# Strassen's scheme for 21 pairs of weight blocks in the front stage of a hybrid encoder layer

### What is the reference?

```
p = einsum('btd,de->bte', rmsnorm(x), w_in) + b_in
b_c, c_c, h_c, z_c, q, k, v, z_s, g_c, g_s = split(p)
y_c = silu(z_c) * (b_c * short_conv(c_c * h_c))      # depthwise, 3 taps
y_s = silu(z_s) * stick_breaking(q, k, v)            # per head
m   = sigmoid(g_c) * (y_c @ w_conv_o) + sigmoid(g_s) * (y_s @ w_sb_o)
out = x + m @ w_o
```

### What was edited?

Two weight blocks that multiply the same input are taken as one 2 x 2 problem: the contraction is cut in two halves of 4 slices (`H`), the two blocks are the two halves of the output rows, and the tokens are cut in two halves of 580 columns (`HALF`, from column `J0` = 14, padded with 6 columns of zeros to `XW`). Strassen's scheme (in Winograd's form, with its sums) needs seven products of half size instead of eight. Each of the seven products, `A11, S1, S2, A12, S3, S4, A22`, is two chunks of 290 columns x 4 slices x 3 = 24 matmuls.

- **Pairs.** (C, h) and (B, z_c) of conv blocks 1 to 7 are 14 pairs (`CONV_PAIRS`); (g_c, g_s) of gate blocks 0 to 6 are 7 pairs. Conv block 0 stays as it was, but its chunk with the meta tokens has 386 columns.
- **Sums of x.** T1 to T4 are made once, of 4 x 580 columns each, during conv block 0: 8 VectorE instructions for each of 4 slices (`x_sums`), and a split into high and low parts, 16 ScalarE and 16 GpSimd instructions.
- **Sums of weights.** For each pair VectorE makes S1 to S4 (4 instructions of 512 elements). Seven operands of 512 elements are split, each by one ScalarE and one GpSimd instruction, where four of the size before (1024) were split by two of each.
- **Joining.** Each product lies in a pair of PSUM banks, all eight banks are in use. ScalarE copies A11 and S1 out (`copies`), VectorE joins the other five (`join`) and does two more additions from SBUF to SBUF.
- **Order.** y_c of each block goes to DRAM and comes back before the "co" products. At the end stand g_c of block 7, eight "co" products in a row, and g_s of block 7 (`FINAL`), 10 products of the form before. The wait of the gate stage for the last y_c is gone; the 8 transposes of the conv state move behind the first product of `FINAL`. The masks that GpSimd makes for attention move behind the splits of the pairs.

```diff
+        def pair(p, first=False):
+            for slot in range(PRODUCTS):
+                pe.wait_ge(rlo_ok, PRODUCTS * p + TURN[slot] + 1)
+                if slot == A11:
+                    pe.wait_ge(ev_ok, joined(p, S3) - 5)
+                elif slot == S1:
+                    pe.wait_ge(ev_ok, joined(p, S4) - 5)
+                elif slot == S2:
+                    pe.wait_ge(ev_ok, joined(p, A22) - 5)
+                elif slot == A12 and first:
+                    pe.wait_ge(d_out, 9)
+                elif slot == S3:
+                    pe.wait_ge(cp_ok, 2 * p + 1)
+                elif slot == S4:
+                    pe.wait_ge(cp_ok, 2 * p + 2)
+                elif slot == A22:
+                    pe.wait_ge(ev_ok, joined(p, S2))
+                out = bank_of[slot]
+                for a in range(2):
+                    rh, rl = moving(slot, a)
+                    for k in range(H):
+                        if first and a == 0 and slot in (S1, S2, S3, A22):
+                            pe.wait_ge(tlo_ok, 4 * k + T_TURN[{S1: T1, S2: T2, S3: T3, A22: T4}[slot]] + 1)
+                        pe.matmul(out[:, a, :], rhi[:, slot, k, :], rh(k), start=k == 0, stop=False)
+                        pe.matmul(out[:, a, :], rhi[:, slot, k, :], rl(k), start=False, stop=False)
+                        mm = pe.matmul(out[:, a, :], rlo[:, slot, k, :], rh(k), start=False, stop=k == H - 1)
+                mm.then_inc(prod_ok, 1)
```

VectorE's part of a pair (`c11` to `c22` are where the four quarters of the two results go):

```diff
+        def pair(p, names_b, c11, c12, c21, c22, next_sums, after_c11, after_c12):
+            b1, b2 = names_b
+            dve.wait_ge(cp_ok, 2 * p + 1)
+            join(p, S2, r2, r0)
+            if next_sums:
+                weight_sums_1(p + 1)
+            join(p, A12, c11, r0, b1)
+            after_c11()
+            if next_sums:
+                weight_sums_2(p + 1)
+            dve.wait_ge(ev_ok, joined(p, A12))
+            join(p, S3, r0, r2)
+            dve.wait_ge(cp_ok, 2 * p + 2)
+            dve.wait_ge(ev_ok, joined(p, S3))
+            dve.tensor_tensor(r2, r2, r1, ALU.add).then_inc(v_ok, 1)
+            dve.wait_ge(v_ok, p + 1)
+            dve.scalar_tensor_tensor(out=c22, in0=r0, scalar=b2, in1=r1, op0=ALU.add, op1=ALU.add).then_inc(c22_ok, 1)
+            join(p, S4, c12, r2, b1)
+            if next_sums:
+                weight_sums_4(p + 1)
+            after_c12()
+            dve.wait_ge(c22_ok, p + 1)
+            join(p, A22, c21, r0, b2)
```

VectorE in conv block 0, with the sums of x between the steps of before, and the same stretch of GpSimd:

```diff
+        x_sums(0, 0)
+        x_sums(0, 1)
+        first_h(0)
+        x_sums(1, 0)
+        first_h(1)
+        x_sums(1, 1)
+        first_h(2)
...
+        taps(0)
...
+        first_b(0)
+        first_b(1)
+        x_sums(2, 0)
+        first_b(2)
+        x_sums(2, 1)
+        first_z(0)
+        x_sums(3, 0)
+        x_sums(3, 1)
+        weight_sums_1(0, True)
+        first_z(1)
+        weight_sums_2(0)
+        weight_sums_4(0)
+        first_z(2)
...
+        w.split_lo(pool, 0, 2)
+        x_sums_lo(0)
+        w.split_lo(pool, 0, 3)
+        x_sums_lo(1)
+        x_sums_lo(2)
+        pair_lo(0, [A11, S1, A12, S3, S2])
+        x_sums_lo(3)
+        pair_lo(0, [A22, S4])
```

More of the change, by code:

```diff
@@ L176, with two, flat @@
 C_HALVES = {5: (0, range(KC // 2)), 6: (0, range(KC // 2, KC)), 7: (1, range(KC // 2)), 9: (1, range(KC // 2, KC))}
+PRODUCTS = 7
+A11, S1, S2, A12, S3, S4, A22 = range(PRODUCTS)
+SPLIT_ORDER = [A11, S1, A12, S3, S2, A22, S4]
+TURN = {slot: n for n, slot in enumerate(SPLIT_ORDER)}
+T1, T2, T3, T4 = range(4)
+T_ORDER = [(T1, 6), (T3, 4), (T2, 7), (T4, 8)]
+T_TURN = {t: n for n, (t, _) in enumerate(T_ORDER)}
+T_STEPS = 8
+CONV_PAIRS = 2 * (KC - 1)
+GATE_PAIRS = KC - 1
+PAIRS = CONV_PAIRS + GATE_PAIRS
+LAST = PAIRS - 1
+FINAL = ["g_c"] + ["co"] * KC + ["g_s"]
+def two(t):
+    return t.rearrange("p (a n) -> p a n", a=2)
+def flat(t):
+    return t.rearrange("p k n -> p (k n)")
 def front(c, d):
@@ L222, in front @@
+    x12, x22 = cs, mid[:, 6 * HALF:7 * HALF]
+    gate = mid[:, 0:LIVE]
+    parts = [part_0[:, 0:LIVE], part_1[:, :]]
+    last_rows = mid[0:2 + NB * 2, 4 * LIVE:4 * LIVE + D]
+    w = WeightTiles(c, ctx, "w", 2, 4, places=[raw] + [
+        t[:, 3:PRODUCTS, :, :].rearrange("p (s a) k n -> p s (a k) n", s=2) for t in (rhi, rlo)])
+    wf = w.continued(1, len(FINAL))
     x_in = [c.sem(f"x_in{i}") for i in range(4)]
@@ L287, in sync @@
             if p == 5:
[L288 to L319, removed]
@@ L321, in sync, with load_pair @@
-        for j in range(3):
-            load_gate(0, j)
+                w.load(sp, 0, 1, block("h", 0))
+        w.load(sp, 0, 2, block("B", 0))
+        w.load(sp, 0, 3, block("z_c", 0))
+        def load_pair(p):
+            if p < CONV_PAIRS:
+                i, two_names = p // 2 + 1, ("B", "z_c") if p % 2 else ("C", "h")
+            else:
+                i, two_names = p - CONV_PAIRS, ("g_c", "g_s")
+            if p:
+                sp.wait_ge(rlo_ok, PRODUCTS * (p - 1) + TURN[A22] + 1)
+                sp.wait_ge(s_ok, 4 * p)
+            for s in range(2):
+                if p == 0:
+                    sp.wait_ge(w.lo_ok, 2 + s + 1 + w.slots)
+                sp.dma_start(raw[:, s, :, :], block(two_names[s], i)).then_inc(pair_in, 16)
@@ L644, in vector @@
[L644 to L654 removed]
+        take_state(0)
@@ new lines, in vector, with nothing, gates @@
+        dve.wait_ge(y_ok, KC)
+        dve.wait_ge(last_ok, 2 * KC)
+        dve.sem_inc(gs_stored, 16)
+        dve.sem_inc(gsig_ok, 4)
+        def nothing():
+            pass
+        def gates(g, more):
+            p = g + CONV_PAIRS
+            dve.wait_ge(gsig_ok, 4 * g + 3)
+            dve.wait_ge(ev_ok, joined(p, A22) - 5)
+            pair(p, (bias("g_c", g), bias("g_s", g)), cs, r2, r0, r1, more, nothing, nothing)
+        with dve.Fori(0, GATE_PAIRS // 2) as i:
+            for b in range(2):
+                gates(2 * i + b, True)
```

722 lines of the change are left out of this document (490 added, 232 removed).

### What did one profiled run look like?

One profiled execution on the slowest core, in us unless ns is written; L12 is line 12 of the kernel. 1 busy time (PEld: TensorE's weight loads), 2 busy tenths in 40 slices (PEclk: granted clock), 3 DMA queues, 4 the chain that ended last, 5 costly groups with the idle time before them and its releaser, 6 DMA issues.

```text
span 1753.8 us, 28112 instructions
## 1 busy us (share of the span) xinstructions
PE 1712.7 (98%) x10469; PEld 1613.8 (92%) x10469; DVE 563.1 (32%) x920; ACT 513.3 (29%) x1225; POOL 365.3 (21%) x328
## 2 busy tenths in 40 slices
PE   8999999999999999999999999999999999799998
PEld 7999999999899999998988889888989887599998
DVE  5323323332100000024444343434343434545311
ACT  6211222211111111224343343424343433421111
POOL 3211221121121212322131212212131310512111
PEclk9999999999999999999999999999999999899999
DMA  5111111111122122343232232323232122544244
GB/s 160 49 37 36 48 36 48 36 48 36 52 77 75 63 75 77 93 111 94 71 98 79 72 92 88 101 79 102 72 111 65 60 64 80 159 144 136 72 128 121
DMA packets 227898, 142.23 MB, mean 81 GB/s; under 512 B 8150, under 2 KB 220710, under 8 KB 227804
## 3 DMA queue, kind: packets, MB, share of 16 engines
q1 hardware_dynamic: 227804, 140.94, 27.1%
HBM read 112.98 MB, written 27.93 MB: 80 GB/s over the span
## 4 chain that ended last, share of the span: by engine, by line
PE 94%; DMA 2%; issue 1%; ACT 1%; SPq 1%; DVE 0%; POOL 0%; DVEq 0%; ACTq 0%; POOLq 0%
PE bank_p L75 22%; PE bank_p L76 21%; PE bank_p L77 21%; PE bank_o L1115 4%; PE bank_z L1057 4%; PE bank_o L76 3%; PE bank_o L75 3%; PE bank_o L77 3%; PE bank_t L1104 2%; PE bank_s L1084 2%; PE bank_s L1129 2%; PE bank_t L1070 2%; DMA wqkv_raw<-y_s_scratch 1%; PE bank_z L76 1%; PE bank_z L77 1%
## 5 line engine op out<-in xcount | busy, mean ns | idle before, releaser
L75 PE MATMUL bank_p<-x_hi,w_hi 128*128 128x384 f32 (+1 forms) x1024 | 350.1, 342 | 5.0 <-ACTq L559 4.3
L76 PE MATMUL bank_p<-x_lo,w_hi 128*128 128x384 f32 (+1 forms) x1024 | 347.8, 340 | 0.0
L77 PE MATMUL bank_p<-x_hi,w_lo 128*128 128x384 f32 (+1 forms) x1024 | 347.8, 340 | 0.0
L158 POOL TENSOR_TENSOR w_lo<-w_raw,w_hi 128x1024 fp32r<-128x1024 f32 x56 | 139.5, 2491 | 557.1 <-ACT w_hi L153 557.1
L75 PE MATMUL bank_p<-wqkv_hi,x_hi 128*128 128x384 f32 (+1 forms) x640 | 219.0, 342 | 2.8 <-DVE v_rows L1366 2.8
L76 PE MATMUL bank_p<-wqkv_lo,x_hi 128*128 128x384 f32 (+1 forms) x640 | 212.2, 332 | 0.0
L77 PE MATMUL bank_p<-wqkv_hi,x_lo 128*128 128x384 f32 (+1 forms) x640 | 212.2, 331 | 0.0
L75 PEld LDWEIGHTS bank_p<-x_hi,w_hi 128*128 128x128 f32 x1024 | 193.4, 189 | 7.2 <-POOL w_lo L158 4.6
L77 PEld LDWEIGHTS bank_p<-x_hi,w_lo 128*128 128x128 f32 x1024 | 193.3, 189 | 0.0
L76 PEld LDWEIGHTS bank_p<-x_lo,w_hi 128*128 128x128 f32 x1024 | 193.2, 189 | 0.0
L1383 DVE TENSOR_TENSOR_SCAN one_minus_beta<-one_minus_beta 128x1040 f32<-128x1040 f32 (+8 forms) x72 | 106.2, 1476 | 59.3 <-ACT one_minus_beta L1227 59.3
(11 more groups left out here) (216 smaller groups left out, 3074.5 us busy)
## 6 DMA issues: line engine op xcount, KB each, us to landing
w_raw<-in_w_in SPq DMA_DIRECT2D x48, 512.0 KB, 3.8
cache_k_rows<-in_cache_k SPq DMA_DIRECT2D x64, 256.0 KB, 3.1
cache_v_rows<-in_cache_v SPq DMA_DIRECT2D x64, 256.0 KB, 3.3
wqkv_raw<-in_w_in SPq DMA_DIRECT2D x24, 512.0 KB, 5.4
m_part_scratch<-gates_out SPq DMA_DIRECT2D x8, 576.0 KB, 2.8
gate_scratch<-gates_out SPq DMA_DIRECT2D x8, 576.0 KB, 2.8
gate_s<-gate_scratch SPq DMA_DIRECT2D x8, 576.0 KB, 3.8
m_part<-m_part_scratch SPq DMA_DIRECT2D x8, 576.0 KB, 4.9
```

What stands on the lines that cost most here:

```text
L75: pe.matmul(out, lh(k), rh(k), start=k == 0, stop=False)
L76: pe.matmul(out, lh(k), rl(k), start=False, stop=False)
L77: mm = pe.matmul(out, ll(k), rh(k), start=False, stop=k == KC - 1)
L158: pool.tensor_tensor(self.lo[:, s, :, :], self.raw[:, s, :, :], self.hi[:, s, :, :].bitcast(F32), ALU.subtract).then_inc(self.lo_ok, 1)
```

### What were the times without the change?

| | |
|---|---|
| Median of 3 runs | 1751.85 us (1750.9 to 1753.19) |
| Profiled execution | 1755.55 us, span 1753.8 us |
| Mean granted TensorE clock | 0.989 of full |
| TensorE (PE) busy | 1712.7 us, 98% |
| VectorE (DVE), ScalarE (ACT), GpSimd (POOL) busy | 563.1, 513.3, 365.3 us |
| TensorE instructions | 10469 matmuls, as many weight loads |

### What did the forecast say?

TensorE, busy 98% of the span, was taken as the bound. Its stretch from conv block 1 to attention falls from 667.6 to 478.0 + 125.4 + 0.9 + 13 = 617.3 us, giving a median of 1701.5, range 1672 to 1728.

### Did it help?

Run time went down by 2.7%.

| | before | after |
|---|---|---|
| Median (lowest to highest), 4 runs each | 1752.52 us (1750.9 to 1757.58) | 1704.82 us (1703.42 to 1706.44) |
| Profiled execution, its span | 1755.55, 1753.8 | 1705.23, 1703.5 |
| Mean granted TensorE clock | 0.989 | 0.987 |

After by before is 0.9725 (0.9709 to 0.974): 47.7 us are saved, 2.7%.

What follows compares the result with a forecast made beforehand.

Steps and rivals of the forecast that it cites:

- The distance: Pairs: 290-column matmuls start 0.1355 us apart, near a constant addition of 0.0152; 3528 of them take 478.0 us.
- A straight line: Pairs: lower bound of the 290-column distance, 0.130 us, drawn through the trace's 256- and 384-column rows.
- The lower bound of the sum: Pairs: least total for the 3528 matmuls, given as 449 us, with 497 as the upper bound.
- No floor: Pairs: weight loads set no floor, as transposes are 0.11 us apart, below the 0.121 streaming time of 290 columns.
- Rival 4: Pairs: the weight load keeps the distance from falling below 0.175 us, 139 us more, 1841; chance 0.05.
- rival 2: Pairs: the addition shrinks with the columns, distance 0.121 to 0.131 us, total 1650 to 1685; chance 0.19.
- rival 5: Conv block 0 and pair 0: the first stretch costs over 20 us, total 1710 to 1730; chance 0.02.
- The start: Conv block 0 and pair 0: late operands and half clock cost 11 to 19 us, 4 if too strict; 13 taken.
- 2.2 us for each of two gaps: Start: two TensorE gaps over 3 us may each cost 2.2 us of half clock.
- the sentence on the lock: Conv block 0: without the VectorE-GpSimd lock it would cost some 4 us, with it the 13 taken.
- `FINAL`: End of the stretch: 10 products of 72 matmuls at 0.1742 us take 125.4 us, the 8 transposes 0.9.
- Steady state at nothing: Pairs after the start: VectorE, at most 21.8 of 22.8 us with blocking, keeps up; no TensorE waiting counted.

Runs made afterwards that it cites:

- experiments 2 and 3: Changed kernel with gate pairs at 290 columns and smaller loads in four products (2: 1708.15 us), or column widths and loads crossed (3: 1676.11 us).
- experiment 1: Changed kernel with the seven products of six gate pairs at 290, 256, 224, 192, 160, 128 and 96 columns, 128 loaded; 1692.66 us.
- experiment 5: Changed kernel with one VectorE weight sum repeated in pairs 1 to 20: ten more, 1796.84 us; four more, 1722.19 against 1709.56 us.
- experiment 2: Changed kernel with gate pairs loading 96, 64, 32, 16 columns in A11, S1, S2, A12, and other start columns in S4, A22; 1708.15 us.
- experiment 6: Changed kernel with GpSimd's splits of the sums in conv block 0 held until the six taps are done; 1702.5 against 1703.75 us.
- three edits together: Changed kernel with splits held behind the taps, slice 3 split earlier, first z_c sigmoid ahead of slice 2's splits; 1704.81 against 1709.56 us.

### Why the prediction held, step by step

**The distance**: 0.1355 taken, 0.1344 measured: 3528 of them are 474 instead of 478 us. The number held, its reason did not. I read two rows that differed in columns and in load and put the difference to the load; experiments 2 and 3 put it to the columns. A straight line from the earlier trace rows gave 0.130, one of the two lower bounds, because 0.1135 of the one row is less than the 0.117 to 0.119 found at 256 columns in a long stream. Why those rows of the kernel before are 4 ns closer stays open. (The lower bound of the sum is 450 us, by 0.0068 on 0.1208, not 449.)

**No floor** was right for 290 columns and by the right row: 0.11 of the transposes is the 0.111 of experiment 1. Rival 4, a floor at 0.175, and rival 2, below 0.131, are out; so is rival 5, a start of over 20 us.

**The start**: 13 taken, 16.6 measured. Block 0 waited 5.3 us (4.1 and 1.2), within the 5 to 7 forecast, and ended 5.15 later. Pair 0 took 108.55 - 84.15 = 24.40 us for four products that need 96 x 0.1344 = 12.90: 11.5, of which 7.2 are waits (forecast 5.5 to 7.5) and 4.3 the half clock. So the waits were forecast well, and so was the clock: the prediction's own parts, at the middle of their ranges, are 6 + 6.5 + 4.4 = 16.9. What was short is the 13 itself, which was taken below them without a reason given. Nor is the 13 block 0 alone, as the sentence on the lock has it; it is block 0 and pair 0. The windows show where the clock went:

```profile
65.00:68.00 3.00, 2.51 (x9) 2.51 (x10) 3.00 (x6) 0.00 (x0) 0.00 (x0) 0.65 0.00 0
93.00:97.00 4.00, 0.08 (x1) 0.00 (x0) 1.51 (x2) 3.15 (x6) 2.71 (x3) 0.50 0.00 0
97.00:100.00 3.00, 2.75 (x11) 2.75 (x12) 1.67 (x2) 1.96 (x4) 3.00 (x3) 0.50 0.01 3
```

```profile
100.00:103.00 3.00, 3.00 (x15) 3.00 (x14) 0.00 (x0) 0.66 (x1) 3.00 (x4) 0.50 0.00 0
103.00:106.00 3.00, 3.00 (x23) 3.00 (x23) 0.48 (x1) 0.00 (x0) 1.14 (x1) 0.93 0.64 180
```

The clock was at 0.50, the level of 1.2 GHz, from about 90 us, after the first gap of pair 0 (3.0 us), through the second (4.2 us) and until about 103 us: TensorE had then worked for some 6 us without a pause. So the price was not 2.2 us for each of two gaps: most of it is this one stretch.

**`FINAL`** with the transposes: 126.3 forecast, 697.78 - 569.72 = 128.1 measured. With 0.9 for the transposes that is 0.1766 for each of the 720 matmuls (24 of them, from 583.87 to 588.11 us, are 0.1767 apart), where I took 0.1742 from a window's count and the earlier trace rows have 0.1752. Why they are this much further apart is not known. The gap before `FINAL` is 0.42 us.

**Steady state at nothing** was right: no wait in pairs 1 to 20. Its working was not. I had 12.8 and 11.3 us of VectorE for the two kinds of conv pair, 21.8 with every GpSimd instruction blocking one; 18.0 is the mean measured. So blocking is some two thirds of the way to its bound, and experiment 5 shows how few instructions more it takes.

**The sum**: 474.0 + 16.6 + 128.1 = 618.7, where 478.0 + 13 + 126.3 gave 617.3. The rest of the span is 1703.5 - 697.8 = 1005.7, 1.5 less than before (1753.8 - 746.6 = 1007.2), which cancels the miss. The four misses are -4.0, +3.6, +1.8 and -1.5. The 3.3 us of the median come from the last step: I took off the 3.7 us by which the profiled execution of before stood above its median, and the one of after stood only 0.4 above.

### What carries over to other kernels?

Where a scheme trades fewer columns for more matmuls, measure the distance of two matmuls at the new width and load before all else: here it fell from 0.1752 to 0.1344 us for 384 to 290 columns, and from 224 columns down it does not fall any more. Work that is moved to engines beside TensorE is priced by its deadline, the time from the end of a product to the next use of its bank, and not by the engine's free share alone. Reordering the work of the start moved the wait to the next operand each time, and the medians told a gain only with three edits together, on one chip.

### What did the runs show of the hardware that I had not expected?

- With 128 columns loaded, fp32r matmuls of 96 to 224 columns all start 0.111 us apart; with 16 loaded, 128 columns start 0.060 apart.
- The addition to columns/2.4 GHz grows from 0.007 us at 128 columns (16 loaded) to 0.015 at 384 (128 loaded); at 290 columns it does not depend on how many are loaded (16 to 128: 0.1325 to 0.134).
- The recorded time of a load did not set the distance in experiment 2: 0.162 us for 96 columns and 0.135 for 64, both in a stream with 0.133 between starts.
- GpSimd's splits and VectorE's two-operand instructions take turns: in the changed kernel the weight sum at L865 takes 1.786 us in its median, and 0.676 at its least. GpSimd pays too: its splits of `conv_parts` (L465) take 1.745 us in their median and 1.265 at their least. The Trainium skill, page "SBUF — State Buffer", section "Who interferes with whom", has the lock; how long the same instruction is held in nearly every pair is what this row adds. `TENSOR_SCALAR`, which reads one tensor, is held as well (2.44 us for two instead of 0.95, experiment 6), so the `TENSOR_SCALAR` in the earlier trace rows is not a case of the rule for two SBUF inputs that the prediction quoted; the `TENSOR_TENSOR` in the earlier trace rows is.

```profile
L865 DVE TENSOR_TENSOR conv_parts<-pair_raw x21: 676/1786/1789, 88.4 to 535.2; 128x512 f32<-128x512 f32 x21
```
